# Stage ends in a three-block kernel: where weights are split, running sums taken, stores waited for and buffers zeroed

## The chip, the cores and the metric

One Trainium2 chip, one of its cores. The metric is the device time of one execution in microseconds (us). The engines are PE (TensorE, matrix products), DVE (VectorE), ACT (ScalarE), POOL (GpSimd) and SP (SyncE, which only issues transfers here); each runs its own instruction stream, and they meet at semaphores.

## The reference, cut to what matters

Three transformer-like blocks run one after the other on 512 tokens of width 1024, all in float32. The first projects its input to q, k, v and gates, with a shift and scale for each block half that come from a vector `c` (`c_act @ w_ada`). The second, in which most of the change lies, is a mixer of three branches:

```python
    o_b = from_chunks(diag_decay_linear_attention(bq, bk, ..., log_a))   # gla: 4 heads of 64
    o_b = gated_rms_heads(o_b, b_g, gla_norm, GLA_HEADS)
    ...
    o_c = from_chunks(diag_decay_linear_attention(cq, to_chunks(k_c, HGRN_HEADS), ..., to_chunks(log_f, HGRN_HEADS)))
    o_c = gated_rms_heads(o_c, c_g, hgrn_norm, HGRN_HEADS)               # hgrn: 4 heads of 128

    y = (jax.nn.sigmoid(m_a) * (o_a @ w_br_a) + jax.nn.sigmoid(m_b) * (o_b @ w_br_b)
         + jax.nn.sigmoid(m_c) * (o_c @ w_br_c))
    return y @ w_out
```

`diag_decay_linear_attention` is attention without softmax in which every channel decays by its own factor per token: the score of a query i and a key j is weighted by exp(cum_i - cum_j), where `cum` is the running sum of `log_a` over the tokens.

## The kernel before, in words

The program is a row of stages (`stage`, line 44). In a stage every engine has its own part; it ends when all engines are through with theirs, and only then does the next one begin.

**Weights.** Products are made of two parts of each operand for precision: `product` (174) issues high x high, high x low and low x high. All weights pass through one ring in plan order: chunk `c` of 512 columns comes in two halves, SP loads each (`load_ahead`, 94, as far as the splits planned plus two), and DVE splits it (`split_piece`, 135): a cast to the high part (line 130), then raw minus high (line 132). A split of half 0 waits until PE has used half 0 of the chunk before (`used`), one of half 1 until PE is through with that chunk. `plan_splits` (122) says how far a stage splits; all stages here end with half 0 of their successor's first chunk split. `cast_piece` and `low_piece` (150, 161) do the same in two steps, the cast on ACT.

**Projections.** `project` (211) runs the chunks of a projection on PE into two sets of four banks. DVE's loop over the chunks is: split half 0 of the next chunk, two steps of the work that is given to it `aside`, split half 1, two more steps, and then the evacuation of the four token tiles, which waits for PE's products quarter by quarter (for `mad` a product into a scratch tile, line 330, and a sum, line 335). What is left of `aside` comes at the end. In `in_qkv`, the first block's first projection of four chunks, `aside` are 16 rows of `w_ada`, loaded by POOL into a ring of two (`ada_ring`, line 1031) and added by DVE to a sum (line 909), one row a step. `project_along` (436) runs a projection beside another computation, whose steps are put between its own by tables of turns; its gates version loads the gate, normalises the heads and turns them for the next projection. A kind of result is `stash`: ACT copies a tile out of PSUM (line 502) and stores it to device memory (505); the last one, `gdn_gates`, stashes `bg` and `cg`, and at its end ACT waits until all stores have landed.

**Decays.** `channel_decay` (2373) makes one branch's attention, for `gla` in two units of two heads (H = 2), for `hgrn` in four units of one (H = 1). A unit has eight steps, one for the diagonal and seven levels. A step on DVE takes the drop of `cum` (2418), raises keys and queries (2428 for the diagonal, 2431 and 2434), waits for PE's scores (2546) and masks them (2444); ACT makes the exponentials (2491). POOL zeroes `keys`, `queries` and `q_tile` first (2406 to 2408), and DVE and ACT wait for all three. The running sums of `hgrn` are made ahead of it, in `hgrn_decay` (2698), the `aside` of `gla_out`: four scans (2737) and four copies of their last columns (2740), one of each per head.

The order of the second mixer (`second_mixer`, 2833) is: `gdn_gates`, `gdn_out` (with `gla_decay` aside), the `gla` decay, `gla_gates`, `gla_out` (with `hgrn_decay` aside), the `hgrn` decay, `hgrn_gates`, `hgrn_out`, and then `closing`.

Of the kernel before, what the change touches and what calls it, by code (L numbers as in the profile page):

```python
# [23 lines left out]
P = 128  # L24
# [186 lines left out]
def project(nc, core, name, xT, runs, kt=KD, loads=(), beside=None, aside=None, after=None):  # L211
# [18 lines left out]
    with stage(nc, name, "free0", "free1", "convolved", "loaded", "first_run", "var_ready", "root_ready", *aside_signals, *after_signals) as (  # L230
            block, free0, free1, convolved, loaded, first_run, var_ready, root_ready, *aside_sems):
        free = (free0, free1)
        after_sems, aside_sems = aside_sems[len(aside_signals):], aside_sems[0:len(aside_signals)]
# [51 lines left out]
        def _(dve):  # L285
# [13 lines left out]
            for n, ((_, number, _, how), first) in enumerate(zip(runs, firsts)):  # L299
# [3 lines left out]
                for j, _, odd, c in pairs(dve, first, number):  # L303
# [6 lines left out]
                    split_piece(nc, core, dve, c + 1, 0)  # L310
                    advance(steps, 2)
# [10 lines left out]
                    for t in range(NT):  # L322
# [113 lines left out]
def project_along(nc, core, name, xT, runs, banks, side, kt=KD):  # L436
# [7 lines left out]
    with stage(nc, name, "freed", *[f"stashed{n}" for n in range(NT if stashing else 0)], "evacuated", "loaded", *side.signals) as (block, freed, *sems):  # L444
# [47 lines left out]
        def _(act):  # L492
# [17 lines left out]
            for n in range(NT if stashing else 0):  # L510
                act.wait_ge(stashed[n], 16 * (stashes // NT))
# [1861 lines left out]
def channel_decay(nc, core, name, units, v, o, masks):  # L2373
# [20 lines left out]
    drop = over(nc, core.row_a, f"{name}_drop", [P, 3, SEQ])  # L2394
    with buffers(nc, keys=[P, 2, SEQ], queries=[P, 2, H, SEQ], scores=[P, 2, H, SEQ], q_tile=[P, H, SEQ], far=[P, FAR, P],
                 bias=[P, FAR], cross=[P, H, FAR, P]) as (keys, queries, scores, q_tile, far, bias, cross):
        with stage(nc, name, "zeroed", "differed", "raised", "keyed", "scored", "masked", "applied", "referred", "raised_far", "far_ready",
                   "far_scored", "crossed", "output", "stored") as (
                block, zeroed, differed, raised, keyed, scored, masked, applied, referred, raised_far, far_ready,
# [1646 lines left out]
```

## Time and profile before

| | us |
|---|---|
| median of 3 runs (4235.4 to 4236.14) | 4235.63 |
| the profiled execution | 4230.31 |
| its span, first to last instruction | 4228.6 |
| PE busy | 3687.7 (87%) |
| DVE busy | 2907.0 (69%) |
| ACT busy | 830.1 (20%) |
| POOL busy | 842.7 (20%) |

Busy shares are means over stages with different limits. What a stage's end costs is read from the timeline of PE: the row that follows a pause has the pause, and who ended it, in brackets behind it; `<-PEq L48` there means that it was the end of a stage.

### The profile page before, as it was taken

The page shows a single profiled execution, that of the slowest core. Times are in us where ns is not written, and L with a number is a line of the kernel's source. Part 1 is how long each engine was busy: PE and PEld are TensorE (multiplying, and loading weights), DVE is VectorE, ACT ScalarE, POOL GpSimd, SP SyncE. Part 2 cuts the span into 40 slices and gives each one's busy share as a digit, 9 for nine tenths or more (in the row PEclk, how much of TensorE's full clock was granted, in tenths as well). Part 3 has the DMA queues.
Part 4 walks back from the last instruction along what each step waited for, and adds up shares of the span by engine and source line. Part 5 has one row for each costly group of instructions (what it writes and reads, how often), then busy time and mean ns, then how long its engine had stood idle before and what let it go on. Part 6 is the DMA issues. An engine that isn't in the chain of part 4 may idle for free. (4 is left out here: it accounts for less than half of the span.)

```text
span 4228.6 us, 41749 instructions
## 1 busy us (share of the span) xinstructions
PE 3687.7 (87%) x14946; PEld 2532.2 (60%) x14946; DVE 2907.0 (69%) x5148; ACT 830.1 (20%) x1653; POOL 842.7 (20%) x778
## 2 busy tenths in 40 slices
PE   5999988778778777777999997976978999999998
PEld 4778775223223222224688786855756777777876
DVE  7653668788888878866665477666867457567775
ACT  1111122111111111101201224315842212411000
POOL 2010014444444444431000000004630000000000
PEclk9999999999999999999999998987989999999999
DMA  6422338999999999995233312129952132123221
GB/s 254 162 89 93 102 109 335 421 423 423 423 423 423 422 419 409 412 422 217 83 130 120 130 51 84 41 74 374 421 229 90 40 105 80 46 91 100 90 94 68
DMA packets 203625, 900.88 MB, mean 213 GB/s; under 512 B 20258, under 2 KB 25138, under 8 KB 124210
## 3 DMA queue, kind: packets, MB, share of 16 engines
q0 software_dynamic: 90448, 656.07, 37.8%
q1 hardware_dynamic: 108080, 233.34, 16.3%
q10 hardware_dynamic: 4900, 8.94, 0.6%
q8 instruction: 112, 1.84, 0.2%
q14 instruction: 85, 0.70, 0.0%
HBM read 869.46 MB, written 40.89 MB: 215 GB/s over the span
## 5 line engine op out<-in xcount | busy, mean ns | idle before, releaser
L130 DVE CAST ring_high<-ring_raw 128x2048 fp32r<-128x2048 f32 (+1 forms) x169 | 195.9, 1159 | 498.7 <-PE psum L178 426.5
L176 PE MATMUL psum<-ring_high,h_features 128*128 128x512 f32 x1128 | 456.1, 404 | 19.1 <-PEq L48 14.9
L178 PE MATMUL psum<-ring_high,h_features 128*128 128x512 f32 x1128 | 445.2, 395 | 0.0
L177 PE MATMUL psum<-ring_low,h_features 128*128 128x512 f32 x1128 | 445.1, 395 | 0.0
L1623 PE MATMUL psum<-slots_ring,evacuation_tmp 128*128 128x512 f32 x672 | 334.2, 620 | 93.0 <-DVE evacuation_tmp L1717 93.0
L132 DVE TENSOR_TENSOR ring_low<-ring_raw,ring_high 128x2048 fp32r<-128x2048 f32 (+1 forms) x169 | 365.0, 2160 | 13.0 <-issue 0.4
L176 PE MATMUL psum<-h_features,ring_high 128*128 128x512 f32 (+3 forms) x888 | 350.3, 394 | 17.1 <-DVEq L286 9.4
L177 PE MATMUL psum<-h_features,ring_high 128*128 128x512 f32 (+3 forms) x888 | 347.4, 391 | 0.0
L178 PE MATMUL psum<-h_features,ring_low 128*128 128x512 f32 (+3 forms) x888 | 346.8, 391 | 0.0
L1839 ACT ACTIVATE weight<-score 128x1 f32<-128x1 f32 x512 | 103.6, 203 | 1125.9 <-DVE score L1724 1125.7
L631 POOL TENSOR_SCALAR mean_var<-mean_var 128x1 f32<-128x1 f32 (+3 forms) x25 | 11.3, 453 | 1498.6 <-DVEq L3480 512.5
L1623 PE MATMUL psum<-slots_features,evacuation_tmp 128*128 128x512 f32 x504 | 250.1, 620 | 64.3 <-DVE evacuation_tmp L1717 64.2
L1623 PEld LDWEIGHTS psum<-slots_ring,evacuation_tmp 128*128 128x128 f32 x672 | 114.6, 190 | 311.9 <-DVE evacuation_tmp L1717 228.4
L176 PEld LDWEIGHTS psum<-ring_high,h_features 128*128 128x128 f32 x1128 | 215.6, 191 | 79.3 <-issue 26.5
L1724 DVE CUSTOM_DVE_ANT_0 slots_ring<-slots_ring,h_tokens 128x1024 f32<-128x1024 f32 x168 | 205.6, 1224 | 76.8 <-DMA slots_ring<-in_peer_uv,expert 74.2
L178 PEld LDWEIGHTS psum<-ring_high,h_features 128*128 128x128 f32 x1128 | 215.1, 191 | 46.3
L177 PEld LDWEIGHTS psum<-ring_low,h_features 128*128 128x128 f32 x1128 | 215.7, 191 | 42.9 <-issue 0.5
L1534 POOL DMA_INDIRECT slots_ring<-in_peer_uv,expert x168 | 176.3, 1049 | 252.1 <-PE psum L1623 237.6
L1623 PEld LDWEIGHTS psum<-slots_features,evacuation_tmp 128*128 128x128 f32 x504 | 86.3, 190 | 227.3 <-DVE evacuation_tmp L1717 164.5
L1623 PE MATMUL psum<-slots_raw,evacuation_tmp 128*128 128x512 f32 x332 | 165.7, 622 | 47.6 <-DVE evacuation_tmp L1717 47.5
L1623 PE MATMUL psum<-slots_mod,evacuation_tmp 128*128 128x512 f32 x336 | 165.7, 617 | 41.8 <-DVE evacuation_tmp L1717 41.7
L176 PEld LDWEIGHTS psum<-h_features,ring_high 128*128 128x128 f32 (+2 forms) x888 | 166.2, 187 | 57.3 <-DVEq L286 10.5
(639 smaller groups left out, 7239.7 us busy)
## 6 DMA issues: line engine op xcount, KB each, us to landing
ring_raw<-in_w_in SPq DMA_DIRECT2D x94, 1024.0 KB, 5.2
ring_raw<-in_w_up_pairs SPq DMA_DIRECT2D x20, 1024.0 KB, 5.0
ada_ring<-in_w_ada POOLq DMA_DIRECT2D x16, 1024.0 KB, 5.2
ring_raw<-in_w_out SPq DMA_DIRECT2D x12, 1024.0 KB, 5.0
moe_entries<-in_const_zero_rows POOLq DMA_DIRECT2D x23, 512.0 KB, 3.9
row_room<-moe_entries SPq DMA_DIRECT2D x23, 512.0 KB, 11.0
moe_results<-rows_out SPq DMA_DIRECT2D x23, 512.0 KB, 7.6
ring_raw<-in_w_down SPq DMA_DIRECT2D x10, 1024.0 KB, 4.9
```

What stands on the lines that cost most here:

```text
L130: nc.vector.tensor_copy(high, whole)
L132: return nc.vector.tensor_tensor(low, whole, high.bitcast(F32), ALU.subtract)
L176: nc.tensor.matmul(out, a[0], b[0], start=start, stop=False)
L177: nc.tensor.matmul(out, a[0], b[1], start=False, stop=False)
L178: return nc.tensor.matmul(out, a[1], b[0], start=False, stop=stop)
L631: nc.gpsimd.tensor_scalar(v, v, eps, None, ALU.add).then_inc(done, 1)
L1534: nc.gpsimd.indirect_dma_start(out=slots[slot_of[n]], out_offset=None, in_=rows, in_offset=bass.IndirectOffsetOnAxis(ap=expert[:, t, i:i + ...
L1623: mm = nc.tensor.matmul(banks(t)[q], diagonal[:, n % DIAGONALS, :], slots[slot_of[n]][:, D + q * BANK:D + (q + 1) * BANK], start=i == (0 i ...
L1724: nc.vector.tensor_tensor_reduce(out=u, in0=u, in1=core.h[:, t, :], scale=1.0, scalar=0.0, op0=ALU.mult, op1=ALU.add, accum_out=score[:, i ...
L1839: nc.scalar.activation(weight[:, i:i + 1], score[:, i:i + 1], ACT.Gelu).then_inc(activated, 1)
```

## The change

What it does, in the order of the program:

- `project`: where `aside` is DVE's alone (`lines_first`, true in `in_qkv`), two of its steps come ahead of the split of half 0 and none between the halves.
- `gdn_gates`: ACT doesn't wait for the stores at its end (`linger`); DVE does, in the `gla` decay, ahead of the second drop. The semaphores of these stores live for the whole program.
- `gdn_out` and `gla_out` (`deferred`): half 0 of the successor isn't split; the decay that follows splits it behind its last mask.
- `channel_decay`: the zeroing is cut in pieces, each with a wait where it is needed first; for H = 1 `q_tile` isn't zeroed.
- `hgrn_decay` makes the running sum of the first head only; the `hgrn` decay makes that of the next head ahead of a unit's seventh mask (`hgrn_sums`).
- `hgrn_out` (`late`): ACT casts half 0 of the successor at its start, and DVE makes the low part behind its last evacuation.

What it moves on the engines. DVE at the start of `in_qkv`, from the first split of that stage; `mod` is the sum, `ada_ring` the row of `w_ada`. Before:

```order
L130 CAST ring_high<-ring_raw 128x2048
L132 TENSOR_TENSOR ring_low<-ring_raw,ring_high 128x2048
L130 CAST ring_high<-ring_raw 128x2048
L132 TENSOR_TENSOR ring_low<-ring_raw,ring_high 128x2048
L909 SCALAR_TENSOR_TENSOR mod_0<-ada_ring_8_307,c_col_1,mod_0 128x2048 x2
L130 CAST ring_high<-ring_raw 128x2048
L132 TENSOR_TENSOR ring_low<-ring_raw,ring_high 128x2048
L909 SCALAR_TENSOR_TENSOR mod_0<-ada_ring_8_307,c_col_1,mod_0 128x2048 x2
```

And now:

```order
L130 CAST ring_high<-ring_raw 128x2048
L132 TENSOR_TENSOR ring_low<-ring_raw,ring_high 128x2048
L920 SCALAR_TENSOR_TENSOR mod_0<-ada_ring_8_307,c_col_1,mod_0 128x2048 x2
L130 CAST ring_high<-ring_raw 128x2048
L132 TENSOR_TENSOR ring_low<-ring_raw,ring_high 128x2048
L130 CAST ring_high<-ring_raw 128x2048
L132 TENSOR_TENSOR ring_low<-ring_raw,ring_high 128x2048
L920 SCALAR_TENSOR_TENSOR mod_0<-ada_ring_8_307,c_col_1,mod_0 128x2048 x4
```

A pair of rows stands ahead of the second split, and then four rows between the splits of one chunk and those of the next.

DVE at the end of `gla_out`, from the last evacuation's sum, into the `hgrn` decay (`logs` holds the running sums). Before:

```order
L335 TENSOR_TENSOR x_tokens<-x_tokens,evacuation_tmp 128x512
L2734 SCALAR_TENSOR_TENSOR logs_76<-logs_76,lb_80,gate_81 128x512 x4
L2737 SCALAR_TENSOR_TENSOR logs_76<-tile_row,logs_76 128x512 x4
L2740 COPY last_79<-logs_76 128x4 x4
L48 UNCONDITIONAL_BRANCH
```

And now:

```order
L340 TENSOR_TENSOR x_tokens<-x_tokens,evacuation_tmp 128x512
L2760 SCALAR_TENSOR_TENSOR logs_76<-logs_76,lb_80,gate_81 128x512 x4
L2770 SCALAR_TENSOR_TENSOR logs_76<-tile_row,logs_76 128x512
L2772 COPY last_79<-logs_76 128x4
L48 UNCONDITIONAL_BRANCH
```

Three scans and three copies have left; they stand in the decay, one pair per head ahead of a mask.

POOL at the start of the `gla` decay. Before:

```order
L56 ISA x5
L2404 UNCONDITIONAL_BRANCH
L2406 MEMSET keys_67 128x1024
L2407 MEMSET queries_68 128x2048
L2408 MEMSET q_tile_70 128x1024
```

And now:

```order
L2416 UNCONDITIONAL_BRANCH
L2419 MEMSET queries_68 128x1024
L2420 MEMSET keys_67 128x512
L2421 MEMSET queries_68 128x1024
L2422 MEMSET keys_67 128x512
L2424 MEMSET q_tile_70 128x1024
```

The half of `queries` that the first step uses is zeroed first, and `q_tile` still last.

The diff, cut:

```diff
@@ project
-    start = plan_splits(core, 2 * core.taken + 1)
+    start = plan_splits(core, 2 * core.taken + (0 if deferred else 1))
...
+    lines_first = aside is not None and aside_pe is None and aside_act is None
...
-                    split_piece(nc, core, dve, c + 1, 0)
-                    advance(steps, 2)
+                    if lines_first:
+                        advance(steps, 2)
+                    if not (deferred or late) or c + 1 < core.taken:
+                        split_piece(nc, core, dve, c + 1, 0)
+                    advance(steps, 2 if not lines_first else 0)
...
+            if late:
+                low_piece(nc, core, dve, core.taken, 0, cast, 1)
             for _ in steps:
                 pass
...
         def _(act):
+            if late:
+                cast_piece(nc, core, act, core.taken, 0).then_inc(cast, 1)
@@ project_along
-            for n in range(NT if stashing else 0):
+            for n in range(NT if stashing and linger is None else 0):
                 act.wait_ge(stashed[n], 16 * (stashes // NT))
@@ channel_decay
+    plan_splits(core, 2 * core.taken + 1)
...
-                nc.gpsimd.memset(keys[:], 0.0).then_inc(zeroed, 1)
-                nc.gpsimd.memset(queries[:], 0.0).then_inc(zeroed, 1)
-                nc.gpsimd.memset(q_tile[:], 0.0).then_inc(zeroed, 1)
+                if H == 2:
+                    nc.gpsimd.memset(queries[:, 0], 0.0).then_inc(zeroed_queries, 1)
+                nc.gpsimd.memset(keys[:, 1, :], 0.0).then_inc(zeroed_keys, 1)
+                nc.gpsimd.memset(queries[:, 1], 0.0).then_inc(zeroed_queries, 1)
+                nc.gpsimd.memset(keys[:, 0, :], 0.0).then_inc(zeroed_keys, 1)
+                if H == 2:
+                    nc.gpsimd.memset(q_tile[:], 0.0).then_inc(zeroed_far, 1)
...
+                    if 1 <= step <= 2:
+                        dve.wait_ge(zeroed_keys, step)
+                    if step == 1 or (step == 0 and H == 2):
+                        dve.wait_ge(zeroed_queries, step + H - 1)
...
                 difference(0)
+                if stored_rows is not None:
+                    for rows in stored_rows:
+                        dve.wait_ge(rows, 32)
                 difference(1)
-                dve.wait_ge(zeroed, 3)
                 key_step(0)
...
+                    if sums is not None and place == STEPS - 2 and u + 1 < len(units):
+                        sums(dve, u + 1)
                     mask_step(step)
+                split_piece(nc, core, dve, core.taken, 0)
...
-                act.wait_ge(zeroed, 3)
+                if H == 2:
+                    act.wait_ge(zeroed_far, 1)
@@ hgrn_decay
-        dve.drain()
-        for h in range(H):
-            nc.vector.tensor_tensor_scan(logs[:, h, :], core.tile_row[:], logs[:, h, :], 0.0, ALU.mult, ALU.add)
-        dve.drain()
-        for h in range(H):
-            nc.vector.tensor_copy(last[:, h, :], logs[:, h, :].rearrange("p (t n) -> p t n", t=NT)[:, :, P - 1])
+        hgrn_sums(nc, dve, core, logs, last, 0)
...
+def hgrn_sums(nc, dve, core, logs, last, h):
+
+    dve.drain()
+    nc.vector.tensor_tensor_scan(logs[:, h, :], core.tile_row[:], logs[:, h, :], 0.0, ALU.mult, ALU.add)
+    dve.drain()
+    nc.vector.tensor_copy(last[:, h, :], logs[:, h, :].rearrange("p (t n) -> p t n", t=NT)[:, :, P - 1])
+    dve.drain()
@@ second_mixer
+                              linger=core.stashed_late if ahead and bound is None else None)
...
-                        aside=decay(gate) if decay is not None else None)
+                        aside=decay(gate) if decay is not None else None, deferred=decay is not None, late=decay is None)
```

## Rows read from the trace of the kernel before

**Rows 1.** Timeline, PE: start, length, engine, line, operation; in brackets the pause before it.

```profile
150.87 1.19 PE L1067 MATMUL psum<-mod,ones 128*128 128x512 f32 x1 [6.36 <-PEq L48]
...
2420.79 1.19 PE L2599 MATMUL psum<-lr,w 16*128 16x512 f32 x1 [3.65 <-PEq L48]
...
2454.10 0.58 PE L2546 MATMUL psum<-queries,qkT 128*128 128x128 f32 x1 [5.96 <-DVE queries L2428]
...
2617.64 0.58 PE L2546 MATMUL psum<-queries,k 128*128 128x128 f32 x1 [16.89 <-DVE queries L2428]
...
2742.24 0.47 PE L176 MATMUL psum<-ring_high,oT 128*128 128x512 f32 x1 [1.15 <-DVEq L286]
```

**Rows 2.** Stretches: length; busy us (instructions) of PE, PEld, DVE, ACT, POOL; PE clock; DMA.

```profile
151.00:156.00 5.00, 5.00 (x9) 2.12 (x9) 4.93 (x5) 1.76 (x3) 0.00 (x0) 0.67 0.23 65
2420.80:2427.50 6.70, 6.70 (x11) 3.57 (x12) 3.94 (x5) 2.71 (x4) 0.00 (x0) 0.50 0.24 78
2454.00:2458.00 4.00, 3.90 (x18) 3.90 (x19) 2.36 (x12) 2.31 (x5) 0.00 (x0) 0.50 0.02 4
2742.00:2746.00 4.00, 3.76 (x16) 3.11 (x17) 1.92 (x2) 0.00 (x0) 0.00 (x0) 1.00 0.10 24
```

**Rows 3.** Timeline, POOL's loads and DVE's sums of `w_ada` rows, end of `in_qkv`.

```profile
129.19 0.53 POOL L1031 DMA_DIRECT2D ada_ring<-in_w_ada  x1 [7.91 <-DVE mod L909]
...
140.07 0.53 POOL L1031 DMA_DIRECT2D ada_ring<-in_w_ada  x1 [7.90 <-DVE mod L909]
...
145.37 2.35 DVE L909 SCALAR_TENSOR_TENSOR mod<-ada_ring,c_col,mod 128x2048 f32<-128x2048 f32 x1 [3.15 <-DMA ada_ring<-in_w_ada]
148.13 2.35 DVE L909 SCALAR_TENSOR_TENSOR mod<-ada_ring,c_col,mod 128x2048 f32<-128x2048 f32 x1 [0.41 <-DMA ada_ring<-in_w_ada]
```

**Rows 4.** Timeline, ACT's queue: the last store of `gdn_gates`.

```profile
2417.79 0.33 ACTq L505 DMA_DIRECT2D stash_cg<-stage_rows  x1
```

**Rows 5.** Timeline, POOL's first memset and DVE's first copy in the `gla` decay.

```profile
2449.57 0.95 POOL L2406 MEMSET keys<- 128x1024 f32 x1 [63.35 <-SPq L48]
...
2453.19 0.86 DVE L2428 COPY queries<-qkT 64x512 f32<-64x512 f32 x2 [3.23 <-POOL q_tile L2408]
```

**Rows 6.** Timeline, a small memset of POOL beside a DVE cast, in `delta`.

```profile
2057.38 1.23 DVE L130 CAST ring_high<-ring_raw 128x2048 fp32r<-128x2048 f32 x1 [0.99 <-PEq L48]
...
2057.60 1.09 POOL L2159 MEMSET pick<- 128x64 f32 x1 [73.75 <-DMA kept_h<-h_tokens]
```

**Rows 7.** Timeline, DVE, end of `gla_out` and start of the `hgrn` decay.

```profile
2597.31 1.22 DVE L130 CAST ring_high<-ring_raw 128x2048 fp32r<-128x2048 f32 x1
2598.61 2.29 DVE L132 TENSOR_TENSOR ring_low<-ring_raw,ring_high 128x2048 fp32r<-128x2048 f32 x1
...
2609.11 4.57 DVE L2737 TENSOR_TENSOR_SCAN logs<-tile_row,logs 128x512 f32<-128x512 f32 x4
...
2614.50 0.69 DVE L2418 TENSOR_TENSOR hgrn_drop<-logs 128x512 f32<-128x512 f32 x1 [0.37 <-PEq L48]
2617.16 0.43 DVE L2428 COPY queries<-q 128x512 f32<-128x512 f32 x1 [1.96 <-POOL q_tile L2408]
```

**Rows 8.** Timeline, DVE behind the `gla` decay; DVE and ACT in the `hgrn` decay.

```profile
2526.45 1.23 DVE L130 CAST ring_high<-ring_raw 128x2048 fp32r<-128x2048 f32 x1 [6.47 <-PEq L48]
...
2633.66 0.69 DVE L2444 TENSOR_TENSOR scores<-psum,masks 128x512 f32<-128x512 f32 x1 [1.24 <-PE psum L2546]
...
2691.22 0.69 DVE L2444 TENSOR_TENSOR scores<-psum,masks 128x512 f32<-128x512 f32 x1 [1.10 <-PE psum L2546]
...
2694.50 0.59 ACT L2515 COPY o<-psum 128x512 f32<-128x512 f32 x1 [5.99 <-PE psum L2575]
```

**Rows 9.** Timeline, the last DVE work of `hgrn_out`; an ACT cast of the same size, later.

```profile
2769.55 0.69 DVE L335 TENSOR_TENSOR x_tokens<-x_tokens,evacuation_tmp 128x512 f32<-128x512 f32 x1
...
2799.22 1.91 ACT L158 CAST ring_high<-ring_raw 128x2048 fp32r<-128x2048 f32 x1 [16.15 <-PE psum L178]
```

More of the change, by code:

```diff
@@ L208, in advance, with project @@
         next(steps, None)
-def project(nc, core, name, xT, runs, kt=KD, loads=(), beside=None, aside=None, after=None):
+def project(nc, core, name, xT, runs, kt=KD, loads=(), beside=None, aside=None, after=None, deferred=False, late=False):
     firsts = [take(core, r[0], r[1]) for r in runs]
     base = firsts[0]
-    start = plan_splits(core, 2 * core.taken + 1)
+    start = plan_splits(core, 2 * core.taken + (0 if deferred else 1))
     idle = lambda turn, odd: turn - (base + (base % 2 != odd)) // 2 + 1
@@ L228, in project @@
     aside_signals, aside_pool, aside_dve, aside_act, aside_pe = aside if aside is not None else ((), None, None, None, None)
+    lines_first = aside is not None and aside_pe is None and aside_act is None
     after_signals, after_pe, after_act = after if after is not None else ((), None, None)
-    with stage(nc, name, "free0", "free1", "convolved", "loaded", "first_run", "var_ready", "root_ready", *aside_signals, *after_signals) as (
+    with stage(nc, name, "free0", "free1", "convolved", "loaded", "first_run", "var_ready", "root_ready", *aside_signals, *after_signals, *(("cast",) if late else ())) as (
             block, free0, free1, convolved, loaded, first_run, var_ready, root_ready, *aside_sems):
         free = (free0, free1)
-        after_sems, aside_sems = aside_sems[len(aside_signals):], aside_sems[0:len(aside_signals)]
+        cast = aside_sems[-1] if late else None
+        after_sems, aside_sems = aside_sems[len(aside_signals):len(aside_signals) + len(after_signals)], aside_sems[0:len(aside_signals)]
         if aside_pool is not None:
@@ L433, with project_along @@
 PAIRED = [(0, 0), (1, 0), (0, 1), (1, 1), (2, 0), (3, 0), (2, 1), (3, 1)]
-def project_along(nc, core, name, xT, runs, banks, side, kt=KD):
+def project_along(nc, core, name, xT, runs, banks, side, kt=KD, linger=None):
     firsts = [take(core, r[0], r[1]) for r in runs]
@@ L443, in project_along @@
     stashing = any(run[3][0] == "stash" for run in runs)
-    with stage(nc, name, "freed", *[f"stashed{n}" for n in range(NT if stashing else 0)], "evacuated", "loaded", *side.signals) as (block, freed, *sems):
+    with stage(nc, name, "freed", *[f"stashed{n}" for n in range(NT if stashing and linger is None else 0)], "evacuated", "loaded", *side.signals) as (block, freed, *sems):
+        if linger is not None:
+            sems = [*linger, *sems]
         stashed, evacuated, sems = sems[0:NT if stashing else 0], sems[NT if stashing else 0], sems[(NT if stashing else 0) + 1:]
@@ L2370, with channel_decay @@
 STEPS = LEVELS + 1
-def channel_decay(nc, core, name, units, v, o, masks):
+def channel_decay(nc, core, name, units, v, o, masks, sums=None, stored_rows=None):
     H = len(units[0][0])
@@ L2638, in gla_branch @@
     units = [([(0, 64, 2 * u * P), (64, 64, (2 * u + 1) * P)], qkT[:, u, :], qkT[:, 2 + u, :], cum[:, u, :], last[:, u, :]) for u in range(2)]
-    channel_decay(nc, core, "gla", units, v, o, masks)
+    channel_decay(nc, core, "gla", units, v, o, masks, stored_rows=core.stashed_late)
 LB, LOG_LB, MINUS_LOG_LB, REST, LOG_REST, EXP, TMP = range(7)
@@ L3958, in build @@
         core.stash = {name: nc.dram_tensor(f"stash_{name}", (P, NT, BANK), F32, kind="Internal").ap() for name in STASHED}
+        core.stashed_late = [sem(f"stashed_late{n}") for n in range(NT)]
         core.stage_rows = over(nc, core.row_a, "stage_rows", [P, NT, BANK])
```

8 lines of the change are left out of this document (4 added, 4 removed).

## The prediction

> **What bounds the kernel now.** TensorE, almost everywhere: so I read PE's own timeline first, looking only for the places where a stage starts late and for what released it, then the engine that released it. The stages that the change touches run from 56 to 151 us (`in_qkv`) and from 2371 to 2771 us (the three branches' gates, last projections and decays). In them PE stands still before the rows of [rows 1]: 6.36 us after `in_qkv`, 3.65 after the first gates, 5.96 before the `gla` decay, 16.89 before the `hgrn` decay. Each holds a stage's end, where all engines wait for the last one, and what PE needs before its first work in the next. Inside the stages PE is nearly continuous, so a gain has to come out of these gaps, and out of the clock behind them: [rows 2] shows 0.50 (1.2 GHz) for the 6.70 us behind the 3.65 us gap, and 1.00 (2.4 GHz) behind the 1.15 us gap at 2742.24.
>
> **In `in_qkv`: lines before splits.** Nothing is added or removed; DVE's sums of pairs of lines of `w_ada` (2.35 us each) stand ahead of the split of the next chunk's first half instead of behind it. Before, PE ends at 150.87 - 6.36 = 144.51, and DVE still waits for the last two lines and adds them until 148.13 + 2.35 = 150.48 [rows 3]. A line starts 145.37 - 140.07 = 5.30 us after its load is issued on POOL, and the next one 2.76 later. Now the pair issued at 129.19 is used as it lands: 134.49 and 137.25 to 139.60; a split takes 1.30 to its low part and 2.29 for it [rows 7], 3.6, so the one behind the pair is done at 143.3; its slots have been loaded again since 136.9, so the last two lines need no wait: 143.3 + 2.4 + 2.4 = 148.1. The stage ends 2.35 us earlier (**-2.35**; bounds 0 and -4, an us or two of landing each way). The price of the order: that split now stands behind a line's landing, and at the two chunk boundaries before, PE needs such a split. The pattern there is the same, 21.8 and 43.5 us earlier: the split is done 143.3 - 129.19 = 14.1 us after the issue, PE wants it 144.51 - 129.19 = 15.3 after: 1.2 us to spare. It costs nothing with that cover, and rival (e) has the price without it.
>
> **End of the first gates: no wait for the stores.** ACT issues the last store at 2417.79, 0.33 us long [rows 4]; PE goes on at 2420.79. From an engine's last work to the next stage's first takes 0.37 (DVE: last copy to 2614.50, [rows 7]), so PE starts at about 2418.5: **-2.3**. The stores land by 2420.4; the wait for them is moved to DVE in the `gla` decay, ahead of its second step, at 2449: nothing is left to wait for, and what is queued behind it on DVE loses nothing. Two bounds for the clock: the new gap is 3.65 - 2.3 = 1.35 us; behind 1.15 the clock was at 1.00, behind 3.65 at 0.50. Near the first, so I take 1.00: half of the 6.70 us, less a little for the start: **-3.2** (bounds 0 and -3.35). If DVE's chain there (a logarithm, two scans, a split) can't follow a faster PE, part of this is lost; the bound of 0 has that in it.
>
> **The deferred splits.** In `gdn_out` DVE no longer splits the next stage's first half (3.5 us) between two groups of evacuations. Gain 0: the last evacuation waits for PE's last product anyway. In the `gla` decay the split lies behind DVE's last mask, where DVE is idle for 6.47 us until the next stage's first work [rows 8], which covers it; without that cover it would cost 3.6. In `gla_out` it is different: DVE is late there, so dropping 2597.31 to 2600.8 moves all that follows by **-3.5**. In the `hgrn` decay the split follows the last mask: 2691.22 + 0.61 to 2695.4, and ACT, last until now, ends at 2695.09 [rows 8]: **+0.35**. One weight load each moves from the projection into the next gates stage, behind the loads of the gate; DVE asks for it only after it has normalised all tokens there: 0, and without that cover a load's landing, some 5.3 us per stage.
>
> **Sums inside the `hgrn` decay.** Ahead of the decay one scan and one copy remain of four each. The four scans take 4.57, all until 2614.50 [rows 7]; one scan, copy and the drains about 1.5, the barrier as before: 2614.50 - 2609.11 = 5.39 against 1.85: **-3.55**. Each of three scans (1.2 + copy + drains = 1.5) now stands ahead of the seventh mask of a head. That mask waits 1.24 us for PE [rows 8], which hides all but 0.3 of each. Bounds 0 and 3 x 1.5; PE has other scores and products queued ahead of the one that needs this mask, so I take 0.
>
> **Zeroing in pieces.** `gla`: DVE copies the queries at 2453.19, when the third memset is done; now after the first, of 128x1024, 0.95 long like the one at 2449.57 [rows 5]: at 2450.55, 2.6 earlier. `hgrn`: no wait at all for the first step; the copy goes from 2617.16 to about 2615.1 [rows 7], 1.95 earlier, and the next step then waits for ACT's first exponential, not for POOL. But the copies now run beside memsets: a memset of 128x64 beside a DVE cast took 1.09 us and ended with the cast [rows 6]. I take off half a memset each: **-2.2** and **-1.7** (bounds 0 to -2.6, and -0.7 to -1.95). The Trainium skill, page "SBUF — State Buffer", section "SBUF: two separate sides", says that GpSimd and a VectorE operation in a 2-port mode take turns on an exclusive lock, held for the whole instruction. The row agrees, with 1.09 us; by the rule in full a copy may find every memset ahead of it, which is rival (b) with 4219.7 in place of 4216.
>
> **`hgrn_out`: ACT rounds.** DVE loses cast and low part between its evacuations (3.5) and gets the low part behind them (2.29): its end moves from 2770.24 [rows 9] by **-1.3**. ACT's cast (1.91, [rows 9]) starts when PE has read half of the last chunk, 5.5 us before PE's end, on an idle ACT: 0. The weight load behind this split leaves 4 us later; what needs it is the next chunk's split, 96 products of 0.235 us [rows 2] further on: 0.
>
> **Sum.** -2.35 - 2.3 - 3.2 - 3.5 + 0.35 - 3.55 - 2.2 - 1.7 - 1.3 = -19.75 us. The profiled execution takes 4230.31 (its span 4228.6 and 1.7 around it), so it would be 4210.6; the median of the runs, 4235.63, is 5.3 longer than that execution, so I forecast 4235.63 - 19.75 = **4216** for the median, -0.47%.
>
> **The rivals.**
> (a) The clock stays at 0.50 behind the new gap in `gdn_out`: for it, that PE's first work there is four short products of 16 rows; against it, the 1.15 us gap. 4216 + 3.2 = 4219.
> (b) The lock decides: the copies wait until the memsets are through (`gla` 0, `hgrn` -0.7), and POOL's issue of the last line waits for the cast of the split, 1.23 us at most, of which 0.5 shows. 4216 + 2.2 + 1.0 + 0.5 = 4219.7. For it [rows 6]; against, that instructions alternate there.
> (c) More starts find the full clock: the gaps ahead of the stage behind `in_qkv` and of the `gla` decay shrink to 6.36 - 2.35 = 4.0 and 5.96 - 2.2 = 3.8. Their first 5 and 4 us ran at a mean of 0.67 and 0.50 [rows 2]: at most 1.65 + 2.0 = 3.65 more, 4212. Against: 0.50 behind 3.65.
> (d) The scans go in series: 3 x 1.3 = 4: 4220.
> (e) Slower: lines that land late in `in_qkv`. DVE stands in a line's wait with the split queued behind it, so a landing of L us, in place of 5.3, costs L - 6.5 at each of two chunk boundaries and L - 5.3 at the end, where 2.35 was gained. With L = 12.7 that is 6.2 + 6.2 + 7.4 - 2.35 = 17.4, all that the other terms give; with L = 15.5 it is 25.8, and the time 4244. For it: nothing but that the order allows it, and DMA queues that PE's weights share; against: 5.30.
> (f) It doesn't do what it says: a stage's end is held by something that these rows don't show, and most of the 19.75 stays: about 4231.
>
> **Chances.** Forecast 0.56 (4213 to 4219), (a) 0.15, (b) 0.10, (c) 0.07, (d) 0.04, (e) 0.03, (f) 0.05. A measurement tells 0.2% (8.5 us) from no change: faster, under 4227.2, is 0.92; the same, (f), 0.05; slower, (e), 0.03. The range runs from below (c) to (a) and (b) together, 4210 to 4223.
>
> **What would show it.** `in_qkv`: PE without a wait inside the stage, DVE's last line without one, the next stage about 148.5. First gates: PE's gap about 1.35 and its clock at 1.00 behind it; if it is 0.50, (a). `gla`: PE's first score about 3.8 us after its last product; 5.9 would be (b). `hgrn`: gap of 16.89 down to about 8; inside it PE's idle pieces as before, the seventh mask at most 0.4 late. `hgrn_gates` starts 0.35 later behind the decay's last product than it did, and the stage behind `hgrn_out` 1.3 sooner behind PE's last product there. I am wrong by much if PE waits for a split within `in_qkv`, or for the scores' masks within the `hgrn` decay.

## The result and the profile after

| | before | after |
|---|---|---|
| median, us | 4236.82 (12 runs, 4235.4 to 4246.32) | 4224.3 (12 runs, 4222.2 to 4228.92) |
| the profiled execution | 4230.31 | 4222.35 |
| its span | 4228.6 | 4220.6 |

The ratio is 0.9968, with a 95% interval of 0.9961 to 0.9975: 12.5 us faster, where 19.75 were forecast. 4224.3 lies 1.3 us above the range's upper end. The sign was right, the size wasn't.

The timeline of PE after the change, the rows that answer to [rows 1]: start, length, engine, line, operation, and in brackets the pause before it.

```profile
149.75 1.40 PE L1078 MATMUL psum<-mod,ones 128*128 128x512 f32 x2 [3.97 <-PEq L48]
...
2417.80 1.95 PE L2625 MATMUL psum<-lr,w 16*128 16x512 f32 x4 [1.51 <-PEq L48]
...
2447.85 0.58 PE L2572 MATMUL psum<-queries,qkT 128*128 128x128 f32 x1 [4.34 <-DVE queries L2448]
...
2601.18 0.80 PE L2572 MATMUL psum<-queries,k 128*128 128x128 f32 x2 [7.91 <-DVE queries L2448]
...
2679.33 0.47 PE L176 MATMUL psum<-ring_high,h_features 128*128 128x512 f32 x1 [1.33 <-PEq L48]
...
2753.76 0.45 PE L745 MATMUL psum<-ident,x_tokens 128*128 128x128 f32 x1 [5.04 <-PEq L48]
```

The four pauses of [rows 1] got shorter: 6.36 to 3.97, 3.65 to 1.51, 5.96 to 4.34, 16.89 to 7.91; the one ahead of `hgrn_gates` (2679.33) grew by 0.35. The `hgrn` decay starts 2617.64 - 2601.18 = 16.46 us sooner. By the end of the second mixer's closing stage, at 2828.13 before and 2810.96 after, the lead is 17.17 us. The whole span is shorter by 8.0 only. So 9 us of the lead were lost behind that point, in code that the change doesn't touch.

In this pair of traces the lead goes from 17.17 to 13.82 in the expert layer, to 5.08 in one stage of the third block, and back to 8.17 in a later one. The first and the last of these scatter in the traces of either kernel: the expert layer, in whose long middle part (207 us) the DMA engines are busy 0.97 of the time, took 303.4 to 307.1 us in five traces of kernels without the edits and 303.7 to 307.1 in twelve with them (303.4 in the first trace of before, 306.7 in that of after); the later stage took 113.7 to 115.2 us in four traces without them and 112.0 to 115.2 in eleven with them. The middle one doesn't scatter in this way.

It is `mlstm`, the eight heads of the third block's first mixer. For each head PE makes one product of 8 rows (`f_row`), then the products of the decayed scores with the values, then the next scores; between two heads stands a group of 12 of the large products of a projection that runs beside them. Its first `f_row` product and the first product of the stage behind it, in the trace of before and in that of after:

```profile
3288.58 2.04 PE L3376 MATMUL psum<-f_row,ident 8*128 8x512 f32 x2 [0.95 <-PEq L48]
...
3384.86 0.47 PE L176 MATMUL psum<-ring_high,h_features 128*128 128x512 f32 x1 [1.00 <-PEq L48]
```

```profile
3274.97 1.09 PE L3407 MATMUL psum<-f_row,ident 8*128 8x512 f32 x2 [0.95 <-PEq L48]
...
3379.78 0.47 PE L176 MATMUL psum<-ring_high,h_features 128*128 128x512 f32 x1 [1.00 <-PEq L48]
```

96.28 us before, 104.81 after: 8.5 us of the lead. Sixty microseconds of the stage's turns, 20 us behind its start, by stretches (length; busy us and instructions of PE, PEld, DVE, ACT, POOL; PE's granted clock; DMA), before and after:

```profile
3308.58:3368.58 60.00, 60.00 (x298) 43.33 (x297) 35.29 (x90) 16.53 (x46) 0.00 (x0) 1.00 0.12 36
```

```profile
3294.97:3354.97 60.00, 60.00 (x250) 46.00 (x249) 31.54 (x78) 15.34 (x44) 0.00 (x0) 0.83 0.12 36
```

PE is busy for all of the 60 us in both (neither profile shows a pause between two products of the stage), but the mean clock is 1.00 before and 0.83 after. The products with the values, in one turn before and in one after:

```profile
3312.21 2.50 PE L3386 MATMUL psum<-v,weights 128*128 128x129 f32 x20
```

```profile
3297.35 4.14 PE L3417 MATMUL psum<-v,weights 128*128 128x129 f32 x20
```

A turn takes 8.60 us before and 10.23 after, and these 20 products have all of the difference: after the change the clock falls to 1.2 GHz while they run, once in every turn. The order of the instructions there is the same. This decides the result, and the first experiments are about it.

### The profile page after: what moved, and what is told of

Same layout as the page of the kernel before. It is cut to its first block and busy times, and to the rows that moved or that the text cites. A ratio compares the mean times of both kernels' runs of the same rounds, so it can differ in the third digit from the quotient of the medians.

```text
span 4220.6 us, 41750 instructions
## 1 busy us (share of the span) xinstructions
PE 3687.1 (87%) x14946; PEld 2535.7 (60%) x14946; DVE 2907.1 (69%) x5147; ACT 831.5 (20%) x1654; POOL 834.3 (20%) x780
## 5 line engine op out<-in xcount | busy, mean ns | idle before, releaser
L130 DVE CAST ring_high<-ring_raw 128x2048 fp32r<-128x2048 f32 (+2 forms) x168 | 194.6, 1158 | 479.3 <-PE psum L178 415.8
L132 DVE TENSOR_TENSOR ring_low<-ring_raw,ring_high 128x2048 fp32r<-128x2048 f32 (+2 forms) x168 | 362.7, 2159 | 13.7 <-issue 1.6
```

The costliest lines, as they stand in the source:

```text
L130: nc.vector.tensor_copy(high, whole)
L132: return nc.vector.tensor_tensor(low, whole, high.bitcast(F32), ALU.subtract)
```

## Experiments on the stage that the change doesn't touch

**The same kernels again.**

> The kernel before once more, unchanged. From the start of the closing stage (PE's first transposition, 2828.13 in the first profile of before, 2810.96 in that of after) to the end of the span it took 1400.5 us, against 1409.6 after the change, though no line of that stretch differs. Theory 1, chance: the clock in that stretch varies from execution to execution in either kernel, and the first profile of before was at the short end: this one shows some 1403 to 1410 there. Theory 2, arrival: the stretch depends on what the kernel did ahead of it, so that each kernel has its own value: 1400.5 again, within 1.5. In both the closing stage starts at 2828 within 2 us. For in_qkv: 88.7 us of products, with the half clock gone at 58.5 (if that is the kernel's own), or up to 90.1 (if it is chance).

> The changed kernel once more, unchanged. Theory 1, chance: the stretch from the start of the closing stage to the end lies anywhere in the band that both kernels share, 1400 to 1410. Theory 2, arrival: 1409.6 again, within 1.5. The gaps ahead of the touched stages repeat within 0.3 in both: 3.97, 1.51, 4.34, 7.91, 5.04, and the closing stage starts at 2811 within 2 us. in_qkv: 90.1 us of products if the longer half clock at its start belongs to the new order, 88.7 to 90.1 if it is chance. Time 12.5 us under the kernel before (0.997).

Median 4236.07 for before (11 runs, 4233.3 to 4246.39; ratio 0.9997, interval 0.9987 to 1.0006) and 4222.91 for the changed kernel (5 runs; 0.9961, 0.9948 to 0.9975). The `mlstm` stage took 96.21 us in the one and 106.38 in the other. Neither theory stands as written: the expert layer of before took 307.1 us this time instead of 303.4, so the first trace of before did have luck there, and that is chance; but the `mlstm` stage repeated itself on either side, and with it the loss. The pauses of the changed kernel repeated too (4.21, 1.51, 4.34, 7.92 and 4.98). Up to the end of the closing stage the lead was 2829.47 - 2810.94 = 18.5.

**The third block cut off.** Edit, in both kernels:

```diff
-core.plan, ... = plan_one(d) + plan_two(d) + plan_three(d), ...
+core.plan, ... = plan_one(d) + plan_two(d) + plan_three(d)[0:1], ...
 second_block(nc, core, d)
-third_block(nc, core, d, out)
+(store core.x, wait for the stores and the last loads)
```

> The kernel before without its third block: it ends behind the expert layer of the second block and stores the tokens as they are, so its output isn't the reference's. It serves as the measure for the next one. The third block takes about 4228.6 - 3131 = 1097 us of the profiled span; this one should take some 3135 to 3150, and its executions should lie closer together than those of the whole kernel (4230 to 4246) if most of that scatter comes from the third block's clock.

> The changed kernel without the third block, cut like the one ahead. Theory 1: the edits gain 17 to 19 us in all executions, up to the entry of the expert layer, and the third block, where the two traces of after show a clock that drops in each turn of the mLSTM heads (104.8 and 106.4 us) and those of before don't (96.3 and 96.2), gives 5 to 9 back. Then this is 16 to 19 us under the cut kernel before. Theory 2: the gain itself is smaller in ordinary executions, or the expert layer takes it back: then the difference is 12.5 here too.

3202.21 us (3199.22 to 3204.59, 5 runs) and 3180.56 (3178.8 to 3182.85, 5 runs): 21.7 us apart. The absolute time was misjudged by some 60 us: the tail of the second block behind the expert layer was left out of the estimate. The difference is what counts: without the third block the edits gain all that was forecast, and theory 2 is out. The end of the closing stage in the two traces, before and after:

```profile
2830.11 1.97 PE L756 MATMUL psum<-ident,x_tokens 128*128 128x128 f32 x8 [4.09 <-DVE x_tokens L846]
```

```profile
2810.17 1.97 PE L767 MATMUL psum<-ident,x_tokens 128*128 128x128 f32 x8 [4.09 <-DVE x_tokens L857]
```

19.9 us here. The mean over five traces without edits and five with all of them is 2828.74 and 2809.72: 19.0.

**A delay ahead of the stage.** Edit, 13 products into a bank that nobody reads in the changed kernel, 9 in the kernel before:

```diff
 with stage(nc, name, "turned") as (block, turned):      # turn_rows, ahead of mlstm
     def _(pe):
+        for _ in range(13):
+            nc.tensor.matmul(core.ps[:, 7, :], core.hT[0][:, 0, 0:P], core.hT[0][:, 0, :], start=True, stop=True)
```

> The kernel before with 9 such products at the same place, 2.05 us of delay. Theory 1: the start falls where it fell in the slowest of the traces with the edits; the stage takes 105 to 106.5 us instead of 96.2, and the median is 4236.5 + 2 + 9 = 4248. Theory 2: 96.2 again and 4238.5.

> The changed kernel with 13 products of 128x512 more, whose result nobody reads, at the start of the small stage ahead of the third block's mLSTM stage: 13 x 0.228 = 3.0 us of delay there and nothing else. Theory 1: whether the clock falls in every turn of the mLSTM loop (104.8 to 106.5 us between the stage's first f_row product and the first product of the next stage, in all six traces of kernels with the edits) or not (96.2 and 96.3 in both traces of before) hangs on the moment at which that stage starts against the clock's own steps, and the edits only shift that moment. Then a delay of 3.0 changes it too: most executions get the short stage, the median is 4224.3 + 3.0 - 8.6 = 4218.7, faster than without the delay, and if not most, then some, in a second group 8 to 9 us under the others. Theory 2: the long stage belongs to the edits in another way (addresses, queues): 104.8 to 106.5 again, and 4227.3.

The kernel before with the delay: 4244.6 (12 runs), in two groups, four runs at 4234.17 to 4236.82 and eight at 4244.25 to 4249.89. Its trace is one of the second group; the stage and its stretch:

```profile
3291.77 1.98 PE L3376 MATMUL psum<-f_row,ident 8*128 8x512 f32 x2 [0.95 <-PEq L48]
...
3398.16 0.47 PE L176 MATMUL psum<-ring_high,h_features 128*128 128x512 f32 x1 [1.00 <-PEq L48]
```

```profile
3311.77:3371.77 60.00, 60.00 (x248) 45.35 (x247) 30.23 (x74) 15.95 (x45) 0.00 (x0) 0.83 0.11 35
```

106.39 us at 0.83, in a kernel without any of the edits: the long form doesn't need the edits, and theory 2 falls. How much of it the delay does is read from times: eight of 12 executions came out at 4244 or more, where without the delay 5 of 19 came out over 4240 and none over 4242.33. The other half missed. The changed kernel with 3.0 us of delay took 4224.7 (7 runs, 4219.89 to 4227.97), 104.81 us at 0.83 in its trace: the delay did not bring it out. Which starts lead to the long form isn't settled by these runs.

**The stage's work alternating more finely.** Edit, in both kernels:

```diff
 for k in range(k2):                                     # project_along, PE
+    at = side.tables["pe"][len(PAIRED) * i + g]
+    if name == "mlstm" and k == k2 // 2 and 8 <= at <= 23:
+        pace.until(at + 1)
```

> The kernel before with one edit in the third block: in the mLSTM stage each of the six groups of 12 products that stand between two heads' small products is parted, six of them ahead of the next scores and six behind, so that the light stretch of each turn (scores, f_row, weights: 5.7 us) is parted too. Theory 1: the clock then stays at 1.00 in the stage's turns in all executions; the stage takes about 96.2 us, the group of executions at 4240 to 4247 is gone, and the median is 4235. Theory 2: the clock still falls, at another place: 100 to 106 us, and two groups as now; then this pair tells nothing of the difference.

> The changed kernel with the same edit of the mLSTM stage. Theory 1: the stage takes 96.2 us instead of 104.8 to 106.4, and the time is 4224.3 - 8.6 = 4215.7, 18 to 20 under b_halved: the whole forecast gain. Theory 2 (the loss sits elsewhere behind 2830): 4223 or more, 12.5 under b_halved, though both traces show the stage alike.

4235.83 for the kernel before (11 runs, 4229.28 to 4238.44; ratio 0.9995, interval 0.9986 to 1.0004) and 4216.12 for the changed one (5 runs, 4212.44 to 4218.6; 0.9955, 0.9942 to 0.9969). The stage in the trace of the changed kernel, its stretches from 20 to 40 us behind the start, and the stretch of the kernel before:

```profile
3271.79 1.09 PE L3410 MATMUL psum<-f_row,ident 8*128 8x512 f32 x2 [0.95 <-PEq L48]
...
3369.82 0.47 PE L176 MATMUL psum<-ring_high,h_features 128*128 128x512 f32 x1 [1.00 <-PEq L48]
```

```profile
3291.79:3301.79 10.00, 10.00 (x43) 7.44 (x41) 3.47 (x9) 2.36 (x7) 0.00 (x0) 0.83 0.01 2
3301.79:3311.79 10.00, 10.00 (x49) 6.95 (x48) 4.25 (x13) 2.36 (x7) 0.00 (x0) 1.00 0.00 0
```

```profile
3307.69:3367.69 60.00, 59.85 (x291) 41.90 (x291) 35.06 (x90) 15.97 (x45) 0.00 (x0) 1.00 0.12 36
```

One fall of the clock is left in the changed kernel's turns, then it stays at 1.00; the stage takes 98.03 us there and 97.56 in the other. With the stage alike in both, the medians are 19.7 us apart. The two stages behind it keep their lengths (189.99 and 112.03 us, against 189.96 and 112.02 in the trace of after), and all five executions lie under all twelve of the changed kernel. So the clock of this one stage is what took the difference between 12.5 and 19.7.

## Experiments on the edits

Here the traces decide, by the pauses that PE makes: the `mlstm` stage moves whole executions by 8 to 10 us either way, more than any edit. What a row shows is compared with the rows of after above.

**Splits ahead of the lines again** (`lines0`).

```diff
-lines_first = aside is not None and aside_pe is None and aside_act is None
+lines_first = False
```

> The changed kernel with the splits of in_qkv ahead of the lines of w_ada again, all else as changed. My theory: the lines cost PE nothing inside the stage, and the end loses 2.35 to 2.4: the gap behind in_qkv is 6.3 instead of 3.97, the kernel 2.4 us slower than the changed one. Rival: the new order costs PE 1.4 us at the stage's start (longer at half clock) and POOL's issue of a line waits for the cast, so that undoing it gives that back: products 88.7 instead of 90.1, POOL's issues 0.53 instead of 0.96, and the time within 1 us of the changed kernel.

4228.43 (8 runs, 4223.88 to 4231.12). The first product behind `in_qkv`:

```profile
151.78 1.19 PE L1078 MATMUL psum<-mod,ones 128*128 128x512 f32 x1 [6.03 <-PEq L48]
```

The stage starts at 55.63 here and at 55.67 in the first trace of after, and in both the clock rises at 61.3 to 61.4, 2.8 us later than in the first trace of before. So the late rise isn't the order's doing, and these two can be compared: 96.15 us to the next stage against 94.08, 2.1 us for the edit. Over all traces the pause behind `in_qkv` is 5.92 to 6.36 in the six with the splits first and 3.35 to 4.69 in the eleven with the lines first, 2.3 apart in the mean. The tail in the trace of after:

```profile
140.65 1.22 DVE L130 CAST ring_high<-ring_raw 128x2048 fp32r<-128x2048 f32 x1
141.03 0.96 POOL L1042 DMA_DIRECT2D ada_ring<-in_w_ada  x1 [2.20 <-DVE mod L920]
...
144.33 2.35 DVE L920 SCALAR_TENSOR_TENSOR mod<-ada_ring,c_col,mod 128x2048 f32<-128x2048 f32 x1
...
147.01 2.35 DVE L920 SCALAR_TENSOR_TENSOR mod<-ada_ring,c_col,mod 128x2048 f32<-128x2048 f32 x1 [0.33 <-DMA ada_ring<-in_w_ada]
```

The last but one line has no wait, the last one 0.33: POOL's issue took 0.96 us beside DVE's cast, against 0.53 in [rows 3].

**The wait for the stores again** (`linger0`).

```diff
-linger=core.stashed_late if ahead and bound is None else None)
+linger=None)
-channel_decay(..., stored_rows=core.stashed_late)
+channel_decay(...)
```

> The changed kernel with the wait for the kept stores at the end of the first gates again (ACT's wait there, none in the gla decay), all else as changed. My theory: the gap ahead of gdn_out is 3.65 again instead of 1.51, and behind it the clock is at 0.50 (the first four products 3.75 us instead of 1.95): 2.1 + 1.8 at the start and in all 4 to 5.4 us slower up to the end of that stage. Rival 1: the clock behind the gap is chance, then 2.1 only. Rival 2: it is DVE's chain in gdn_out that sets its end, then 2.1 or less is left at the gla decay's start, since DVE catches up.

4223.03 (5 runs). The rows are those of before again, and the stretch of [rows 2]:

```profile
2419.41 1.61 PE L2625 MATMUL psum<-lr,w 16*128 16x512 f32 x2 [3.65 <-PEq L48]
...
2451.08 0.58 PE L2572 MATMUL psum<-queries,qkT 128*128 128x128 f32 x1 [4.33 <-DVE queries L2448]
```

```profile
2419.40:2426.10 6.70, 6.69 (x12) 3.71 (x13) 3.93 (x5) 3.12 (x4) 0.00 (x0) 0.53 0.23 78
```

The same stretch in the trace of after:

```profile
2417.80:2424.50 6.70, 6.70 (x18) 4.46 (x19) 3.83 (x5) 3.71 (x5) 0.00 (x0) 0.75 0.32 115
```

The wait is worth 3.65 - 1.51 = 2.14. The clock isn't kept behind the short gap: it is at 1.00 for the four short products (1.95 us instead of 3.75) and falls then, from 2420.4 to 2423.6. The stage's products take 25.71 us after the change, and 2451.08 - 4.33 - 2419.41 = 27.34 here: 1.6 us, half of what was forecast. In all the wait costs 3.8 us up to the end of that stage, where 4 to 5.4 were expected of this run.

**The splits in the projections again** (`defer0`) **and the sums ahead of the decay again** (`sums0`).

```diff
-deferred=decay is not None, late=...                    # defer0
+deferred=False, late=...
-    split_piece(nc, core, dve, core.taken, 0)           # end of channel_decay
```

```diff
-hgrn_sums(nc, dve, core, logs, last, 0)                 # sums0
+(four scans, then four copies)
-channel_decay(..., lambda dve, h: hgrn_sums(...))
+channel_decay(...)
```

> The changed kernel with the split of the next stage's first half inside gdn_out and gla_out again, and none at the end of the two decays. My theory: nothing in gdn_out; in gla_out DVE is late and the gap ahead of the hgrn decay goes from 7.91 to 11.4 (the 3.5 us of one split); the hgrn decay's end 0.35 sooner (gap ahead of hgrn_gates 1.33 to 0.98): 3.2 slower in all at the closing stage. Rival: DVE has slack in gla_out now that the sums are gone from its end, and the gap grows by less than 2.

> The changed kernel with the four scans and four copies of the hgrn sums ahead of the decay again. My theory: the gap ahead of the hgrn decay goes from 7.91 to 11.5 (5.39 instead of 1.85 us on DVE), inside the decay PE's pauses stay as they are (0.98 to 1.26 us each): 3.5 slower at the closing stage. Rival (the scans inside are not free): the decay, 77.4 to 78.2 us with the sums inside, gets 1 to 4 us shorter, and the net loss is under 2.5.

4226.22 (9 runs) and 4226.72 (12 runs, 4213.35 to 4236.16, five of them below 4220). PE's first score of the `hgrn` decay, in the first and in the second:

```profile
2602.19 0.58 PE L2570 MATMUL psum<-queries,k 128*128 128x128 f32 x1 [11.43 <-DVE queries L2447]
```

```profile
2602.95 0.58 PE L2572 MATMUL psum<-queries,k 128*128 128x128 f32 x1 [11.43 <-DVE queries L2448]
```

Both went from 7.91 to 11.43: 3.5 us each, as the theory had it. With the split back in `gdn_out` that stage's work keeps its length (30.07 us from its first product to the first score of the `gla` decay, against 30.05), and the pause ahead of `hgrn_gates` is 0.98 again. The decay itself, from its first score to the next stage, takes 78.16 us with the sums ahead of it and 78.15 with them inside: they are free there. Five executions of `sums0` lie under all of the changed kernel's, though its own stages are 3.5 us longer: the short form of `mlstm` would give that, but its one trace is of the long form (104.82), so this is read from times alone.

**Whole memsets and the early split again** (`zl0`).

```diff
-(memsets of half tiles, each with its own wait)
+(three whole memsets; DVE and ACT wait for all three ahead of the first step)
-late=decay is None)
+late=False)
```

> The changed kernel with two edits undone that lie in different stages, so that their gaps tell them apart: the memsets whole again and all three waited for ahead of the first step of both decays, and the projection behind the hgrn gates with DVE's split again instead of ACT's cast. My theory: the gap ahead of the gla decay goes from 4.34 to 5.95 (1.6, since the copies beside the memsets took 1.87 us instead of 0.86 and kept 1.0 of the 2.6), ahead of the hgrn decay from 7.91 to 9.9, and ahead of the closing stage from 5.0 to 5.74; 4.3 us slower at the closing stage. Rival for the hgrn decay: POOL is through there by 2602.05, 0.85 behind PE's first score, so that whole memsets cost 1.0 there and not 2.0.

4218.39 (4 runs, 4215.88 to 4226.05). The `gla` decay, the `hgrn` decay and the closing stage:

```profile
2446.68 0.58 PE L2564 MATMUL psum<-queries,qkT 128*128 128x128 f32 x1 [5.96 <-DVE queries L2440]
...
2603.38 0.80 PE L2564 MATMUL psum<-queries,k 128*128 128x128 f32 x2 [9.87 <-DVE queries L2440]
...
2756.91 0.66 PE L745 MATMUL psum<-ident,x_tokens 128*128 128x128 f32 x2 [5.74 <-PEq L48]
```

1.6, 1.96 and 0.7 us: the numbers expected, and the rival for `hgrn` is out. The median is 5.9 us lower than the changed kernel's all the same. The one traced execution is the slowest of the four, 4226.05, with the long form of `mlstm` (104.86); the other three, 4215.88 to 4219.23, would fit the short form, which no trace shows. By the whole kernel's time alone these two edits would look like a loss.

**Two small edits more** (`better`).

```diff
 nc.gpsimd.memset(queries[:, 0], 0.0).then_inc(zeroed_queries, 1)
+pool.wait_ge(keyed, 1)
-load_ahead(core, sp, core.splits + 2)                   # project
+load_ahead(core, sp, core.splits + (1 if late else 2))
```

> The changed kernel with two more edits: in the gla decay POOL waits behind its first memset until DVE has copied the queries, so that copy and memset don't run beside each other; and in the projection behind the hgrn gates SP leaves the load behind the late split to the next stage, so that the stage's end doesn't wait for it. My theory: the copies take 0.86 us instead of 1.87 and the gap ahead of the gla decay goes from 4.34 to 3.35; the second step's key waits for its memset instead, 0.5 later than now, which PE's first scores (3.5 us) hide; the gap ahead of the closing stage goes from 5.0 to 4.5. 1.5 us sooner at the closing stage. Rival for the first: it wasn't the memset that drew the copies out but the two copies' own rows (64 partitions each), and the gap stays at 4.3.

The start of the `gla` decay after the change, and in this kernel:

```profile
2444.93 0.95 POOL L2419 MEMSET queries<- 128x1024 f32 x1 [59.57 <-SPq L48]
...
2445.92 1.87 DVE L2448 COPY queries<-qkT 64x512 f32<-64x512 f32 x2 [0.43 <-POOL queries L2419]
2446.29 1.23 POOL L2421 MEMSET queries<- 128x1024 f32 x1
```

```profile
2445.14 0.86 DVE L2449 COPY queries<-qkT 64x512 f32<-64x512 f32 x2 [0.43 <-POOL queries L2419]
...
2446.05 0.60 PE L2573 MATMUL psum<-queries,qkT 128*128 128x128 f32 x3 [3.33 <-DVE queries L2449]
...
2752.33 0.66 PE L745 MATMUL psum<-ident,x_tokens 128*128 128x128 f32 x2 [4.51 <-PEq L48]
```

Without a memset beside them the two copies take 0.86 us instead of 1.87, and the pause is 3.33 instead of 4.34. In the trace of after the second copy ends at 2445.92 + 1.87 = 2447.79, 0.27 behind the memset's end at 2446.29 + 1.23 = 2447.52. The Trainium skill, page "SBUF — State Buffer", section "SBUF: two separate sides", describes an exclusive lock that GpSimd and VectorE take for a whole instruction. The traces agree, here with 1.0 us. The closing stage's pause is 4.51 instead of 5.04: the stage's end had waited for SP, whose load stood behind the late split, as the trace of after shows:

```profile
2750.56 2.29 DVE L165 TENSOR_TENSOR ring_low<-ring_raw,ring_high 128x2048 fp32r<-128x2048 f32 x1
2752.88 0.37 SPq L101 DMA_DIRECT2D ring_raw<-in_w_out  x1
```

4221.62 (5 runs, 4220.87 to 4222.53; ratio 0.9965, 0.9952 to 0.9978): by the whole time it isn't told apart from the changed kernel.

**All together** (`best`): the changed kernel with the edits of `better` and of `a_halved`.

> The changed kernel with the parted groups of the mLSTM stage and the two edits of the run named better (POOL waits for the copies in the gla decay; SP leaves the load behind the late split to the next stage). By theory 1: 1.5 us under a_halved, 4214, the fastest of all; if the clock still falls in the mLSTM stage, 4221 to 4223.

4218.57 (5 runs, 4215.69 to 4222.63; 0.9961, 0.9947 to 0.9975). It beats the kernel before, but isn't told apart from `a_halved`, whose interval it shares, and the 1.5 us forecast for the two small edits don't show in the whole. The fastest version measured is `a_halved`, 4216.12.

## Why the prediction was wrong

Point by point, with the step as it was put, and what it measured:

| step | forecast | measured | by |
|---|---|---|---|
| `in_qkv`, lines first | -2.35 | -2.1 | `lines0` |
| first gates, no wait | -2.3 | -2.14 | pause 3.65 to 1.51 |
| first gates, clock | -3.2 | -1.6 | 27.34 to 25.71 us |
| `gla` zeroing | -2.2 | -1.6 | `zl0`, pause 5.96 to 4.34 |
| `gla_out`, split gone | -3.5 | -3.5 | `defer0` |
| sums inside | -3.55 | -3.5 | `sums0` |
| `hgrn` zeroing | -1.7 | -1.96 | `zl0` |
| `hgrn` decay, end | +0.35 | +0.35 | pause 0.98 to 1.33 |
| `hgrn_out`, late | -1.3 | -0.7 | `zl0` |
| sum | -19.75 | -16.8 | |

**The step that failed is the last one**: "I forecast 4235.63 - 19.75". It took for granted that what lies behind the touched stages keeps its length and passes the lead on. None of the rivals (a) to (f) had the loss there. The `mlstm` stage, 500 us further on, has a short and a long form of 96 and 105 to 106 us. The kernel before runs mostly in the short one: its two traces are of it, and its median of 4236 agrees with the 4235.83 of `b_halved`, whose trace is at 97.56 us and none of whose 11 runs lies over 4238.44. All nine traces of whole kernels with the edits and the stage's order as it was are of the long one. With the stage evened out the gain is 19.7, without the third block 21.7. That the loss lies in the clock of this stage is shown; why the edits bring the stage into its long form is not: the kernel before takes it too behind a small delay, and a delay did not bring the changed kernel out of it.

**The sum of the terms** held within 3 us of what the rows of single edits give, 16.8. The lead at the end of the closing stage, 19.0 in the mean of five traces each, is 2 us more than these add up to. In the same ten traces 0.8 of it are there ahead of the first gates (at 2371) and 1.0 comes in `gla_gates` and `gla_out`; their cause stays open.

**Three sizes were off.** The clock behind the first gates: the bound of 0.50 or 1.00 was taken from what lay directly behind a gap, and the trace shows a third outcome, 1.00 for the first 2.6 us and 0.50 for the 3.2 behind them. Rival (a) was half right. The zeroing in `gla`: half a memset was taken off for the copies beside it, and they lost a whole microsecond, so that 0.6 of the 2.2 that rival (b) takes away here are gone; in `hgrn` nothing is, and of the 0.5 for POOL's issue 0.33 show. `hgrn_out`: "the weight load behind this split leaves 4 us later ... 0" overlooked that SP issues this load within the stage, so that the stage's end, 0.5 us behind DVE's, waits for SP. The prediction had gone through the queues that the load feeds, but not the end that it holds up. Besides, it adds 0.61 for the last mask of the `hgrn` decay where [rows 8] has 0.69; the +0.35 that follows holds.

**What held**: the order of PE's pauses and their sizes, the cover for the scans and for the deferred split, no wait of PE for a split inside `in_qkv`. Rival (c) is nearly out: behind `in_qkv` and ahead of the `gla` decay the first 5 and 4 us ran at 0.66 and 0.61, against 0.67 and 0.50 before, which gives 0.4 of its 3.65 us. Rivals (d) (scans in series) and (e) (late lines) are out: 78.15 us against 78.16, and a line was used 144.33 - 138.30 = 6.0 us after its issue, when DVE came to it, without a wait.

The first two traces' spans differ by 8.0 us where the medians differ by 12.5: the profiled execution of before, 4230.31, is 6.5 us under its median, and 3.7 of these lie in the expert layer, as its second trace shows (307.1 us there).

## What to carry to other kernels

A sum of stages can come out near (19.0 us by the end of the closing stage where 19.75 were forecast) and the kernel's time still be off, when a later stage has two lengths: where PE is busy throughout and its clock still falls in each turn of a loop in one trace and not in another, price the other length as a rival of its own, even if the change doesn't touch that stage. Judge small edits by the rows of their own stages, and even out a stage with two lengths in both kernels before comparing times. When an instruction moves to a stage's end, follow each thing that its completion releases within that stage, loads on SP too.

## What the runs showed of the hardware that was not expected

- PE busy for 60.00 of 60.00 us at a granted clock of 1.00 in one kernel and 0.83 in another, with the same instructions in the same order. The Trainium skill, page "TensorE: Matmul & The Clock Gate", section "HAM oscillation — how this bites in real kernels", describes a clock that falls in every turn of a loop, and ties it to PE's waits for DMA between the turns. Here the profile shows no pause of PE in the turns and the clock falls all the same, so the measurement decides. With the group of 12 large products parted into twice six the clock stayed at 1.00 in the kernel before and fell once more, then stayed, in the changed one.
- With a delay of 2 us ahead of that stage 8 of 12 executions of the kernel before took 4244 us or more, where without it none of 19 did; the one traced had the stage at 106.39 us and 0.83.
- Two copies of 64 rows beside a memset took 1.87 us, and alone 0.86; a load's issue on POOL beside a cast 0.96, and alone 0.53.
